# The memory's norm from rows fetched a second time, and a new order of transfers and engines behind the fourth weight unit

## What was changed

The memory is fetched a second time, as rows (1 MB), in the queue ahead of the rows of x. ScalarE squares and sums each of its two tiles in one pass, so the squares of the transposed memory, VectorE's four sums and the two transposes of the total are gone. In the queue, spare units 8 and 9 now come between the two halves of the rows of x, and the tiles of x alternate with units 12 to 15. TensorE makes the strip product behind key unit 7, and turns the root of x only behind the second value slab. ScalarE and VectorE handle units 4 to 17, the tiles of h and the keys in a new order. (`N_MEM` is -2 and `N_X` is -1.)

```diff
-        mem_sq = sb("mem_sq", [P, CHUNKS, 2 * MEM], F32, 48)
+        mem_rows = sb("mem_rows", [P, MEM // P, D], F32, 48)
...
-            return norm + (3 if norm == N_MEM else 2)
+            return norm + 1
...
             load_spare(4, 5, 6, 7)
+            sp.dma_start(mem_rows[:, :, :], mem_tokens.rearrange("(t p) d -> p t d", p=P)).then_inc(mem_rows_landed, 16)
             load_rows(0)
+            load_spare(8, 9)
             load_rows(1)
-            load_spare(8, 9)
             sp.dma_start(par[:, :], params).then_inc(par_landed, 16)
-            load_x(0)
-            load_x(1)
             load_spare(10, 11)
-            load_x(2)
-            load_x(3)
+
             for s in range(SLOTS):
+                load_x(s)
                 load(3, s)
...
-            act.wait_ge(strip_done, 1)
-            act.activation(strip, side[0:HEADS_B, 2, 0:2 * P], ACT.Copy).then_inc(strip_ready, 1)
+            def take_strip():
+                act.wait_ge(strip_done, 1)
+                act.activation(strip, side[0:HEADS_B, 3, 0:2 * P], ACT.Copy).then_inc(strip_ready, 1)
...
-            def mem_squares(c):
-                if c == 0:
-                    act.activation(mem_sq[:, 0, 0:MEM], mem_tile(0), ACT.Square)
-                    act.activation(mem_sq[:, 0, MEM:2 * MEM], mem_tile(1), ACT.Square).then_inc(mem_squared, 1)
-                    return
-                act.activation(mem_sq[:, c, :].rearrange("p (a b) -> p a b", a=2), mem_in[:, 2 * c:2 * c + 2, :],
-                               ACT.Square).then_inc(mem_squared, 1)
+            def mem_squares():
+
+                act.wait_ge(mem_rows_landed, 16)
+                for t in range(MEM // P):
+                    act.activation(mem_rows[:, t, :], mem_rows[:, t, :], ACT.Square, accum_out=stat_col[:, 4 + t:5 + t])\
+                       .then_inc(mem_summed, 1)
...
-            for c in range(CHUNKS):
-                mem_squares(c)
             unit_high(4, 5, 6, 7)
-            x_squares(0, 1)
+            mem_squares()
+            x_squares(0)
             root(N_MEM, MEM // P)
+            x_squares(1)
+            unit_high(8, 9)
             x_squares(2, 3)
-            unit_high(8)
+            take_strip()
             root(N_X)
-            unit_high(9, 10)
+            unit_high(10, 11)
             x_high(0)
+            unit_high(12)
             x_high(1)
-            unit_high(11)
             x_high(2)
-            unit_high(12)
+            unit_high(13)
             x_high(3)
-            unit_high(13)
-            x_high(4)
             unit_high(14)
             take_values(0)
+            x_high(4)
+            unit_high(15)
             x_high(5)
-            unit_high(15)
             x_high(6)
             unit_high(16)
+            x_high(7)
             unit_high(17)
-            x_high(7)
             take_values(1)
...
-                if norm == N_MEM:
-                    pe.wait_ge(mem_added, CHUNKS)
-                    pe.wait_ge(strip_ready, 1)
-                else:
-                    pe.wait_ge(square_added, KT * (norm + 1))
+                pe.wait_ge(square_added, KT * (norm + 1))
...
+            def strip_product():
+
+                pe.wait_ge(tables_landed, 16)
+                pe.matmul(side[0:HEADS_B, 3, 0:2 * P], tables_sb[:, 2 * P:2 * P + HEADS_B], tables_sb[:, 0:2 * P],
+                          start=True, stop=True).then_inc(strip_done, 1)
+
...
             for c in range(CHUNKS):
                 for i in range(EARLY):
                     key_part(c, i, c == 0 and i == 0)
-                if c == 0:
-                    pe.wait_ge(tables_landed, 16)
-                    pe.matmul(side[0:HEADS_B, 2, 0:2 * P], tables_sb[:, 2 * P:2 * P + HEADS_B], tables_sb[:, 0:2 * P],
-                              start=True, stop=True).then_inc(strip_done, 1)
-            key_unit(4)
+            for i in range(4, KT):
+                key_unit(i)
+            strip_product()
             pe.wait_ge(consts_landed, 32)
-            total(N_MEM, MEM)
-            for i in range(5, KT):
-                key_unit(i)
             spread(N_MEM, MEM)
+            value_slab(0, 0)
+            value_slab(0, 1)
+            pe.wait_ge(strip_ready, 1)
             spread(N_X, SEQ)
-            value_slab(0, 0)
-            for i in range(1, SLOTS):
-                value_slab(0, i)
+            value_slab(0, 2)
+            value_slab(0, 3)
             for i in range(SLOTS):
                 value_slab(1, i)
             two(R_LONG, 0, h, (act_low, KT))
...
-                if norm == N_X:
+                if norm == N_MEM:
+                    dve.wait_ge(mem_summed, n)
+                elif norm == N_X:
                     dve.wait_ge(x_summed, n)
...
-            def add_mem_squares(c):
-                dve.wait_ge(mem_squared, c + 1)
-                at_least(dve, mem_added, c - 1)
-                dve.tensor_tensor(sum_sq[:, :], sum_sq[:, :] if c > 1 else mem_sq[:, 0, :], mem_sq[:, c, :], ALU.add)\
-                   .then_inc(mem_added, 1)
-
...
-            for c in range(1, CHUNKS):
-                add_mem_squares(c)
-            dve.wait_ge(mem_added, CHUNKS - 1)
-            dve.tensor_tensor(sum_sq[:, 0:MEM], sum_sq[:, 0:MEM], sum_sq[:, MEM:2 * MEM], ALU.add)\
-               .then_inc(mem_added, 1)
-            unit_low(4, 5, 6)
+            unit_low(4, 5, 6, 7)
             mean_square(N_MEM, MEM)
-            unit_low(7)
-            mean_square(N_X, SEQ)
-            unit_low(8, 9)
+            unit_low(8)
             dve.wait_ge(par_landed, 16)
             dve.wait_ge(rstd_ready, 1)
             dve.tensor_copy(rstd_mem, side[:, 2, 0:MEM]).then_inc(rstd_mem_kept, 1)
             dve.wait_ge(rstd_mem_kept, 1)
             take_k(2, 3)
+            unit_low(9)
+            mean_square(N_X, SEQ)
+            unit_low(10, 11)
             dve.wait_ge(rstd_ready, 2)
             x_tiles(0, 1)
-            unit_low(10)
+            unit_low(12)
             x_tiles(2)
-            unit_low(11)
+            unit_low(13)
             x_tiles(3)
             take_k(0)
-            unit_low(12)
+            unit_low(14)
             x_tiles(4)
-            unit_low(13)
-            x_tiles(5)
             take_k(1)
-            unit_low(14)
-            x_tiles(6)
             unit_low(15)
+            x_tiles(5, 6)
+            unit_low(16)
             x_tiles(7)
-            unit_low(16)
+            unit_low(17)
             low_tile(KT, KT - 1, h_high, h_low, SEQ)
-            unit_low(17)
...
+        "mem_tokens": np.ascontiguousarray(a["mem"][0]),
```

More of the change, by code:

```diff
@@ L96, with build @@
 N_MEM, N_X, N_LN, N_FFN, N_FINAL, N_LAST = range(-2, 4)
-def build(nc, weights, x, x_tokens, mem, params, consts, tables, rows_g, out):
+def build(nc, weights, x, x_tokens, mem, mem_tokens, params, consts, tables, rows_g, out):
     with ExitStack() as ctx:
@@ L258, in build @@
         mem_landed = [sem(f"mem_landed{i}") for i in range(CHUNKS)]
-        mem_squared = sem("mem_squared")
-        mem_added = sem("mem_added")
+        mem_rows_landed = sem("mem_rows_landed")
+        mem_summed = sem("mem_summed")
         par_landed = sem("par_landed")
```

## The computation

```python
def _rmsnorm(x, g):
    r = lax.rsqrt(jnp.mean(x * x, axis=-1, keepdims=True) + EPS)
    return (x * r) * g

h = _rmsnorm(x, norm_mix_g)             # feeds all projections w_in
...
memn = _rmsnorm(mem, norm_mem_g)
k, vm = jnp.split(memn @ w_kv, 2, axis=-1)
...
u, ug = jnp.split(p_b, 2, axis=-1)      # the first projections of h that are computed
```

## The kernel as it stood

| | before |
|---|---|
| time, median of 3 | 1207.19 us (1207.09 to 1207.2) |
| the profiled execution's own time | 1207.47 us |
| its span | 1205.5 us |
| TensorE matmul busy | 1198.7 us (99%) |
| VectorE busy | 829.0 us (69%) |
| ScalarE busy | 496.5 us (41%) |
| the chain that ended last, by engine | PE 98%, ACT 1%, DMA 1% |
| mean granted TensorE clock | 0.999 |
| TensorE idle from 0 to 130 us, as its waits list it | 1.3 us at the start, 0.2 us before the fifth key unit |

### Its profile

One profiled execution on the slowest core, in us unless ns is written; L12 is line 12 of the kernel. 1 busy time (PEld: TensorE's weight loads), 2 busy tenths in 40 slices (PEclk: granted clock), 3 DMA queues, 4 the chain that ended last, 5 costly groups with the idle time before them and its releaser, 6 DMA issues.

```text
span 1205.5 us, 16064 instructions
## 1 busy us (share of the span) xinstructions
PE 1198.7 (99%) x5712; PEld 995.4 (83%) x5712; DVE 829.0 (69%) x1296; ACT 496.5 (41%) x800; POOL 7.0 (1%) x17
## 2 busy tenths in 40 slices
PE   9999999999999999999999999999999999999998
PEld 8888888888888888888888888888888888887786
DVE  6858897797889987553367866566654444778862
ACT  7634233233333324552244544334433332355643
POOL 1000000000000000000000000000000000000000
PEclk9999999999999999999999999999999999999999
DMA  9632232222222232243322332233253334221211
GB/s 352 238 108 87 87 104 88 70 89 87 70 88 95 97 105 89 87 175 104 104 88 70 105 107 89 100 104 101 89 161 124 105 105 139 88 71 54 79 62 70
DMA packets 36818, 127.66 MB, mean 106 GB/s; under 512 B 4032, under 2 KB 6480, under 8 KB 36512
## 3 DMA queue, kind: packets, MB, share of 16 engines
q1 hardware_dynamic: 34864, 119.29, 29.2%
q0 software_dynamic: 896, 6.08, 1.5%
q10 hardware_dynamic: 1008, 1.61, 0.4%
HBM read 124.85 MB, written 4.21 MB: 107 GB/s over the span
## 4 chain that ended last, share of the span: by engine, by line
PE 98%; ACT 1%; DMA 1%; SPq 0%; issue 0%; DVE 0%
PE acc L937 81%; PE acc L954 3%; PE side L1302 2%; PE acc L1302 2%; PE acc L959 2%; PE acc L1263 1%; PE side L1224 1%; PE acc L974 1%; PE acc L1033 1%; PE side L1095 1%; PE side L1115 1%; PE side L1050 1%; PE acc L1050 1%; PE acc L1235 1%; DMA w_raw<-weights 1%; PE side L1105 0%
## 5 line engine op out<-in xcount | busy, mean ns | idle before, releaser
L1336 DVE TENSOR_TENSOR w_low<-w_raw,w_high 128x1024 fp32r<-128x1024 f32 x204 | 247.1, 1221 | 39.1 <-ACT w_high L540 35.8
L540 ACT ACTIVATE w_high<-w_raw 128x1024 fp32r<-128x1024 f32 x204 | 212.1, 1051 | 63.6 <-PE acc L937 48.8
L937 PE MATMUL acc<-h_high,w_high 128*128 128x512 f32 x880 | 218.0, 390 | 0.0
L937 PE MATMUL acc<-h_high,w_low 128*128 128x512 f32 x880 | 217.4, 389 | 0.0
L937 PE MATMUL acc<-h_low,w_high 128*128 128x512 f32 x880 | 217.4, 389 | 0.0
L937 PEld LDWEIGHTS acc<-h_low,w_high 128*128 128x128 f32 x880 | 165.2, 188 | 34.3
L937 PEld LDWEIGHTS acc<-h_high,w_low 128*128 128x128 f32 x880 | 165.3, 188 | 34.2
L937 PEld LDWEIGHTS acc<-h_high,w_high 128*128 128x128 f32 x880 | 164.6, 188 | 33.7
L1414 DVE SCALAR_TENSOR_TENSOR convs<-long_u,par,convs 128x510 f32<-128x510 f32 (+28 forms) x232 | 170.3, 734 | 6.6
L1630 DVE TENSOR_TENSOR gate<-acc,gate 128x512 f32<-128x512 f32 x16 | 11.1, 691 | 51.9 <-PE acc L937 50.4
L937 PE MATMUL acc<-f_high,w_high 128*128 128x512 f32 x176 | 43.8, 389 | 0.0
(11 more groups left out here) (347 smaller groups left out, 1745.6 us busy)
## 6 DMA issues: line engine op xcount, KB each, us to landing
w_raw<-weights SPq DMA_DIRECT2D x204, 512.0 KB, 3.2
w_spare<-weights SPq DMA_DIRECT2D x8, 512.0 KB, 12.3
x_rows<-x_tokens SPq DMA_DIRECT2D x2, 1024.0 KB, 13.3
x_in<-x SPq DMA_DIRECT2D x4, 512.0 KB, 15.7
x<-x POOLq DMA_DIRECT2D x1, 2048.0 KB, 8.6
rows_dram<-strip_dram POOLq DMA_DIRECT2D x1, 2048.0 KB, 9.2
w_raw<-weights SPq DMA_DIRECT2D x6, 256.0 KB, 6.4
bias<-rows_dram POOLq DMA_DIRECT2D x1, 1024.0 KB, 6.9
```

The costliest lines, as they stand in the source:

```text
L540: act.activation(w_high[:, s, :], raw_of(m, s), ACT.Copy).then_inc(weight_high, 1)
L937: mm = pe.matmul(acc[:, bank, 0:width], w[:, s, (skip + b) * P:(skip + b + 1) * P], moving[v][:, k, :], start=first and b == 0 and w is w_ ...
L1336: dve.tensor_tensor(w_low[:, s, :], raw_of(m, s), w_high[:, s, :].bitcast(F32), ALU.subtract)\
```

## Measured

The edit cost 0.72% of the run time.

The changed kernel takes 1216.1 us (median, 1215.55 to 1217.03), the kernel before 1207.2 us: a ratio of 1.0072, with a 95% interval of 1.006 to 1.0085, 8.9 us slower. The profiled execution took 1215.55 us with a span of 1213.8 us, 8.3 us over the span of before.

The account below looks back on a forecast made before the run. The prediction took TensorE to bound the kernel, opening included. The removed work alone would give 1206.9 us; with TensorE standing 5 to 6 us before the first product of h, it predicted 1212.8 us, range 1210.3 to 1215.0.

Parts of the forecast that it names:

- The wait in front of the first product of h: Before the first product of h, TensorE stands 5 to 6 us because unit 17's high part ends at about 58.3.
- Nothing gave this back later: Behind the first product of h, TensorE is 99% busy, so the 5 to 6 us it stood are not recovered.
- TensorE's wait costs only its length: At the first product of h, the forecast counted 5 to 6 us of standing, with nothing for slower products behind it.
- the removed work is worth next to nothing: In the opening, two transposes (about 0.15 us in the pipeline) and a 0.2 us wait leave TensorE's path; squares and sums were off it.
- the second fetch of 1 MB makes no weight unit late: In the full queue, the second copy of the memory adds 1 MB, and no unit was found that it makes late.

## Looking back

### Why the prediction was right in the mechanism and wrong in the size

**The main cause.** The change makes the kernel slower, 1216.1 us for 1207.2, because ScalarE's new list rounds the scaled tile of x first and the next weight unit after it, while VectorE's list takes that unit's low part before it scales the next tile. So the two engines wait for each other in turns of 3.5 us, and unit 17, which the first product of h needs, is rounded at 57.8 to 58.8 us; TensorE is through with the memory's values at about 53.5. With ScalarE's list alone put in another order, each unit ahead of the tile of its turn, and everything else of the change kept, the kernel took 1207.18 us against 1207.38 us for the kernel before, in the same session, and unit 17 was rounded at 50.5 us. Unit 17's data did not hold it up: in the changed kernel its transfer was issued at 44.77 us and landed 3.2 us later, almost 10 us before it was rounded, and TensorE was through with unit 13, whose slot it takes, at 47.0 us. It stood behind a tile in ScalarE's list. The Trainium skill, "TensorE: Matmul & The Clock Gate", in the section "Architectural detail: the array is 16× 32×32, not 1× 128×128", calls ScalarE's and VectorE's queues strict FIFO; the trace agrees, with a rounding of 1.04 us that starts at 57.80 behind a wait of 1.95 us for another operand.

**The wait in front of the first product of h was foreseen, and nearly in its size.** The forecast was scaling from 37.2 us, unit 12's low part at 39.5, turns of 3.5 us and unit 17's high part done at 58.3; measured were 37.45, 39.83, turns of 3.53 to 3.54 and 58.84. The first product of h started at 59.05 us in place of 52.43, 6.6 us late, where about 5.9 were reckoned. Nothing gave this back later, as forecast.

**The step that failed was that TensorE's wait costs only its length.** The sum took TensorE to stand for 5 to 6 us and added that length alone; it had no term for what the wait does to the clock. TensorE stood idle for 5.5 us, the granted clock fell to 0.50 (the lower level, 1.2 GHz) in that time, and it came back to 1.00 at 62.5 us, behind the first products of h. In that stretch products of 512 columns stood 0.43 us apart, later 0.23 us, and the first 32 products of h took 68.03 - 59.05 = 8.98 us in place of 59.69 - 52.43 = 7.26: 1.72 us more. The Trainium skill, "TensorE: Matmul & The Clock Gate", Part 1, "What's actually happening", states that the clock gate is throttled by default and that activity releases it; the trace agrees, 0.50 behind the idle stretch and 1.00 again while products run.

The two terms make up the whole of the profiled loss:

| | us |
|---|---|
| first product of h later, 59.05 - 52.43 | 6.62 |
| its 32 products slower, 8.98 - 7.26 | 1.72 |
| sum | 8.34 |
| spans, 1213.8 - 1205.5 | 8.3 |

With the wait filled by products of zeros the start stayed late (58.70 us), the clock stayed at 1.00, the 32 products took 7.38 us, 1.60 us less than in the change, and the kernel took 1213.62 us against 1207.38: 6.2 us of loss remain out of 8.9. That is the term of the wait measured by itself, and a time close to the 1212.8 us of the forecast; the clock's term is what put the result above the forecast's upper bound of 1215.0.

**That the removed work is worth next to nothing holds.** The forecast gave it 0.3 us. The transposes, the sums and the short wait of 0.2 us are gone, and with the wait at the end taken away by the other order of ScalarE's list the time is that of before (ratio 0.9999, 0.9989 to 1.0008); a gain of 0.3 us is too small to be told from none there. But for that wait of 0.2 us TensorE had been busy throughout in that stretch, so squares and sums saved on the other two engines had no wait of TensorE to shorten.

**That the second fetch of 1 MB makes no weight unit late was right, as far as TensorE is concerned.** It is still in the kernel of 1207.18 us, in which TensorE waits for nothing behind its start. It does make the rows of x late, which come behind it in the queue: ScalarE squares the first of them from 24.89 us in the changed kernel, right behind a wait for their transfer, and from 21.74 us in the kernel before. The later root of x costs nothing by itself: in the kernel of 1207.18 us x is scaled from 37.28 us, which is early enough when ScalarE rounds each unit ahead of its turn's tile.

**The order alone is enough.** The kernel before, with the tiles put ahead of the units on ScalarE and its early root kept, took 1213.41 us against 1207.38. There the slabs of values came 3.53 us apart in place of 2.73, four of them behind a wait of 0.5 us and one behind 0.4 us for their units. Scaling began at 32.63 us there, 4.8 us earlier than in the change, yet the first product of h came only 1.2 us earlier (57.86 for 59.05); its turns of 3.53 us began a unit earlier, with unit 11.

**What stays open.** The executions of the change lie between 1215.55 and 1217.03 us, those with the wait filled between 1213.37 and 1213.82, and the profiled execution of the change is its fastest. That the others stayed longer at the lower clock would fit: the slowest has a mean granted clock of 0.996, the other three 0.997. It is not shown, since rows exist only for the fastest. So it also stays open why filling the wait won 2.7 us by the medians (8.9 less 6.2), where the profiled executions with and without the filling differ by 1.94 us, of which the faster products make 1.60 and an earlier start of the products of h 0.35.

### What to carry to other kernels

When two engines work through fixed lists and hand data both ways, write out one turn: if each list puts what the other waits for behind what it waits for itself, the turn costs the whole ring of steps that wait for one another (here 3.53 us) and not the busier engine's share of it (here VectorE's, 2.40 us or 3.0 us a turn when ScalarE's units went first), though neither engine looks busy. Put work that is ready, such as the rounding of weights that have landed, ahead of work that needs the partner's next result. And price an idle stretch of TensorE by its length and by the slow products behind it, by rows at the lower clock.

### What the runs showed of the hardware that was not expected

An idle stretch of 5.5 us cost 1.72 us more, in products of 512 columns that stood 0.43 us apart in place of 0.23 at a granted clock of 0.50. Five waits of 0.4 to 0.5 us each and one of 1.6 us, in the kernel before with the tiles put ahead of the units on ScalarE, left the granted clock at 1.00 from 30 to 74 us.

A short wait costs more than the waits list: in that kernel each slab had a wait of 0.5 us listed, but the slabs stood 3.53 - 2.73 = 0.8 us further apart. The rest is not listed as waiting: the first group of four products behind a wait is listed with 1.19 us in place of 1.07, and the listed wait begins only at the modelled end of the group before, which is 0.16 us behind the place where the next group starts when nothing holds it up (1.07 us long, 0.91 us apart).
